# Weights stored in HBM as the chunks that are loaded, one contiguous 16 KB row per partition

### Which function is being tuned?

```python
mod = silu(c) @ w_ada + b_ada                  # (B, 6*1024)
sh1, sc1, g1, sh2, sc2, g2 = split(mod, 6)
u = rmsnorm(h, norm1_w) * (1 + sc1) + sh1
q, k, v, og, cb, cc, cx, ga, gb = split(u @ w_in)            # w_in 1024 x 8192
y_ret  = (silu(og) * groupnorm(retention(rot(q), rot(k), v))) @ w_ret_out
y_conv = (cb * causal_conv(cc * cx, conv_w)) @ w_conv_out
h = h + g1 * ((sigmoid(ga) * y_ret + sigmoid(gb) * y_conv) @ w_o)
u2 = rmsnorm(h, norm2_w) * (1 + sc2) + sh2
h = h + g2 * (square(relu(u2 @ w_ff1)) @ w_ff2)              # 4096 hidden
return rmsnorm(h, final_norm_w)
```

### What does the change do?

On the host, every weight matrix is rearranged into its chunks: each chunk is [128, 4096] f32, and row p holds, side by side, all that partition p gets of this chunk (8 pieces of 512 columns, or 4 of 1024 for the first four). The DMA then reads one row of 16 KB in HBM per partition and writes one of 8 KB. The order of the loads, the slots, the semaphores, the values in SBUF and all matmuls stay as they were.

```diff
-    w_ada = din("w_ada", [1024, 6144])
+    w_ada = din("w_ada", [12, 128, 4096])
...
-    w_in = din("w_in", [1024, 8192])
-    w_ro = din("w_ro", [1024, 1024])
...
+    w_in = din("w_in", [16, 128, 4096])
+    w_ro = din("w_ro", [2, 128, 4096])
...
         def wchunk(m, r0, c0):
-            return m[r0:r0 + 1024, c0:c0 + 512].rearrange("(kc p) n -> p kc n", p=128)
+            i = r0 // 1024 * 2 + c0 // 512
+            return m[i:i + 1, :, :].rearrange("a p n -> p (a n)")
 
         def ada(v, n):
-            return wchunk(w_ada, 0, v * 1024 + n * 512)
+
+            i = 4 + 2 * (2, 4, 3, 5).index(v) + n
+            return w_ada[i:i + 1, :, :].rearrange("a p n -> p (a n)")
 
         def adak(v, kh):
-            return w_ada[kh * 512:(kh + 1) * 512, v * 1024:(v + 1) * 1024].rearrange("(kc p) n -> p kc n", p=128)
+            i = 2 * (1 - v) + kh
+            return w_ada[i:i + 1, :, :].rearrange("a p n -> p (a n)")
...
-                    dst = ring[slot_of[c]][:, :, :]
-                    if c < 4:
-                        dst = dst.rearrange("p (kc a) n -> p kc (a n)", a=2)
+                    dst = ring[slot_of[c]][:, :, :].rearrange("p k n -> p (k n)")
                     pool.dma_start(out=dst, in_=chunks[c]).then_inc(wl[slot_of[c]], 16)
...
+def pack(m):
+
+    r, c = m.shape[0] // 1024, m.shape[1] // 512
+    a = m.reshape(r, 8, 128, c, 512).transpose(0, 3, 2, 1, 4)
+    return np.ascontiguousarray(a.reshape(r * c, 128, 4096))
+
+
+def pack_ada(m):
+    rows = [m[kh * 512:(kh + 1) * 512, v * 1024:(v + 1) * 1024].reshape(4, 128, 1024).transpose(1, 0, 2).reshape(1, 128, 4096)
+            for v in (1, 0) for kh in range(2)]
+    cols = [pack(m[:, v * 1024:(v + 1) * 1024]) for v in (2, 4, 3, 5)]
+    return np.ascontiguousarray(np.concatenate(rows + cols))
```

More of the change, by code:

```diff
@@ L62, in build_program @@
     gnw_d = din("gnw_rep", [128, 1024])
-    w_in = din("w_in", [1024, 8192])
-    w_ro = din("w_ro", [1024, 1024])
[L65 to L68, removed]
+    w_in = din("w_in", [16, 128, 4096])
+    w_ro = din("w_ro", [2, 128, 4096])
+    w_co = din("w_co", [2, 128, 4096])
+    w_o = din("w_o", [2, 128, 4096])
+    w_ff1 = din("w_ff1", [8, 128, 4096])
+    w_ff2 = din("w_ff2", [8, 128, 4096])
     convw_d = din("convw", [128, 24])
@@ L1920, in make_in_maps @@
     shared = dict(
-        w_ada=f32(inputs["w_ada"][0]),
+        w_ada=pack_ada(f32(inputs["w_ada"][0])),
         bT=np.ascontiguousarray(f32(inputs["b_ada"][0]).reshape(48, 128).T),
@@ L1924, in make_in_maps @@
         fnw_rep=rep(inputs["final_norm_w"]), gnw_rep=rep(inputs["ret_gn_w"][0]),
-        w_in=f32(inputs["w_in"][0]), w_ro=f32(inputs["w_ret_out"][0]), w_co=f32(inputs["w_conv_out"][0]),
-        w_o=f32(inputs["w_o"][0]), w_ff1=f32(inputs["w_ff1"][0]), w_ff2=f32(inputs["w_ff2"][0]),
+        w_in=pack(f32(inputs["w_in"][0])), w_ro=pack(f32(inputs["w_ret_out"][0])), w_co=pack(f32(inputs["w_conv_out"][0])),
+        w_o=pack(f32(inputs["w_o"][0])), w_ff1=pack(f32(inputs["w_ff1"][0])), w_ff2=pack(f32(inputs["w_ff2"][0])),
         convw=np.ascontiguousarray(f32(inputs["conv_w"][0]).reshape(3, 8, 128).transpose(2, 1, 0).reshape(128, 24)),
```

### What does the profiler show before the change?

The page is one execution under the profiler, slowest core; times in us unless marked ns, Lnnn a source line. Parts: engine busy times, 40 slices in busy tenths (PEclk is TensorE's granted clock), DMA queues, the critical chain, the costliest instruction groups (busy, mean ns, idle before and its releaser), DMA issues.

```text
span 1291.4 us, 18598 instructions; the slowest of 8 cores (1284.6 to 1291.4 us)
## 1 busy us (share of the span) xinstructions
PE 1221.8 (95%) x6352; PEld 584.6 (45%) x6352; DVE 513.5 (40%) x966; ACT 424.7 (33%) x729; POOL 483.9 (37%) x501
## 2 busy tenths in 40 slices
PE   2588999999999999999999999999999999999997
PEld 0244444444444455555444444444444444444444
DVE  5556567776222267776116333510000450000145
ACT  2364443222111157777422222343310123331012
POOL 1368000100100078886644222266640236662012
PEclk8789999999999999999999999999999999999999
DMA  9949900964833310001781223995445459746223
GB/s 170 205 135 219 165 1 1 131 98 66 131 46 53 47 37 2 2 1 34 105 170 53 98 99 71 195 176 91 73 71 93 106 145 188 118 66 97 41 99 123
DMA packets 86157, 123.27 MB, mean 95 GB/s; under 512 B 4656, under 2 KB 69168, under 8 KB 86064
## 3 DMA queue, kind: packets, MB, share of 16 engines
q0 software_dynamic: 67632, 70.26, 38.1%
q1 hardware_dynamic: 16128, 43.69, 10.5%
q10 hardware_dynamic: 2304, 8.13, 1.5%
HBM read 175.54 MB, written 16.78 MB: 149 GB/s over the span
## 4 chain that ended last, share of the span: by engine, by line
PE 85%; DMA 7%; DVE 3%; POOL 2%; issue 2%; ACT 1%; DVEq 0%; SPq 0%; POOLq 0%; ACTq 0%
PE PS L482 81%; DMA ring<-w_in 6%; DMA X<-x_pre 1%; PE PS L883 1%; PE PS L770 1%; PE PS L790 1%; PE PS L781 1%; PE PS L782 1%; POOL ring L1704 0%; PE PS L551 0%; POOL Z L1728 0%; PE PS L746 0%; POOL rstd L1709 0%; PE PS L757 0%; PE PS L743 0%
## 5 line engine op out<-in xcount | busy, mean ns | idle before, releaser
L482 PE MATMUL PS<-X,ring 128*128 128x512 bf16 x2560 | 568.7, 380 | 6.0 <-ACT scr L1136 4.5
L482 PEld LDWEIGHTS PS<-X,ring 128*128 128x128 bf16 x2560 | 250.0, 98 | 305.8 <-issue 10.8
L482 PE MATMUL PS<-ring,Z 128*128 128x512 bf16 (+1 forms) x912 | 205.1, 379 | 5.6 <-DMA ring<-w_in 2.8
L482 PEld LDWEIGHTS PS<-ring,Z 128*128 128x128 bf16 x912 | 89.3, 99 | 110.4 <-issue 12.2
L1656 DVE TENSOR_TENSOR AR<-PS,G_t 128x512 f32<-128x512 f32 x16 | 11.1, 692 | 294.9 <-PE PS L482 294.9
L482 PE MATMUL PS<-Y,ring 128*128 128x512 bf16 x512 | 123.2, 386 | 5.1 <-DVE Y L1463 2.8
L1234 ACT ACTIVATE scr<-PS 128x512 f32<-128x512 f32 x128 | 76.3, 598 | 140.7 <-PE PS L482 130.8
L482 PE MATMUL PS<-ring,X 128*128 128x512 bf16 x512 | 117.8, 379 | 0.9 <-DVE AR L1514 0.2
L482 PE MATMUL PS<-ring,Y 128*128 128x512 bf16 (+1 forms) x528 | 113.6, 373 | 0.0
L1846 POOL TENSOR_TENSOR Z<-scr 128x512 bf16<-128x512 f32 x64 | 66.4, 1041 | 38.8 <-ACT scr L1234 38.7
L1846 POOL TENSOR_TENSOR Y<-scr 128x512 bf16<-128x512 f32 x64 | 66.7, 1042 | 36.8 <-ACT scr L1234 36.6
(11 more groups left out here) (182 smaller groups left out, 1332.2 us busy)
## 6 DMA issues: line engine op xcount, KB each, us to landing
ring<-w_ff POOLq DMA_DIRECT2D x32, 1024.0 KB, 8.9
ring<-w_in POOLq DMA_DIRECT2D x17, 1024.0 KB, 22.8
ring<-w_ada POOLq DMA_DIRECT2D x12, 1024.0 KB, 12.9
scr<-x_main SPq DMA_DIRECT2D x23, 512.0 KB, 8.3
scr<-h1s SPq DMA_DIRECT2D x32, 256.0 KB, 4.0
y<-scr ACTq DMA_DIRECT2D x15, 512.0 KB, 4.2
h1s<-scr SPq DMA_DIRECT2D x12, 512.0 KB, 6.6
scr<-x_pre SPq DMA_DIRECT2D x8, 512.0 KB, 13.5
```

The lines of the kernel that those rows point to most:

```text
L482: return pe.matmul(out, lhsT, rhs, start=k == 0, stop=k == last)
```

### What were the times without the change?

| | before |
|---|---|
| median of 3 runs | 1293.6 us (1292.42 to 1294.44) |
| the profiled execution | 1292.94 us |
| its span on the slowest core | 1291.4 us |
| PE / DVE / ACT / POOL busy | 1221.8 / 513.5 / 424.7 / 483.9 us |
| weight queue (q0) | 67632 packets, 70.26 MB written, 38.1% of 16 engines' span |
| SyncE's queue (q1) | 16128 packets, 43.69 MB, 10.5% |
| HBM read / written | 175.54 / 16.78 MB |

### What did the forecast say?

The prediction took the start to be bound by the chain of waits for the first five weight loads. Saving 4.5 us there plus 0.5 us of later ring waits gave 1293.6 - 5 = 1288.6 us, range 1280 to 1296.

### Faster or slower?

Run time went up by 1.0%.

The change makes the kernel slower: 1306.8 us (median of 4 runs, 1306.59 to 1307.42) against 1293.2 us (1292.42 to 1294.44), a ratio of 1.0105 with a 95% interval of 1.0087 to 1.0123. The profiled execution took 1307.04 us and its slowest core spans 1305.4 us, 14.0 us more than before. The median core spans 1303.9 us against 1287.6, 16.4 more: before, the slowest core stood 3.8 us above the median, now 1.5.

The account below looks back on a forecast made before the run.

Parts of the forecast that it names:

- past 150 us faster weights would buy almost nothing: Past 150 us TensorE is busy nearly throughout, so faster weight loads were to gain almost nothing there.
- The 3.8 us of TensorE's waits for `w_in`: TensorE's waits for ring loads, taken as lying past 150 us and as 3.8 us in all.
- the 0.5 us to be won later: Part of the ring waits left after the start, expected to save 0.5 us.
- The step that failed: At the start, whatever the five first loads save, nearly the whole kernel saves, as the next inputs wait for the fifth.
- 4.5 were forecast: Saving taken for the first five weight loads at the start: 4.5 us of the 5 us total.
- large packets move the start's bytes faster: In the first five loads, 16 KB rows were to cut load time, by 3.2 to over 10 us.
- a sum of 3.2: Saving on the first five loads from fitting a fixed cost per packet: 4 x 0.5 + 1.2 = 3.2 us.
- a bound of over 10: Start's saving in us if weight loads rose from about 18 GB/s per engine to the 26 GB/s of 4 KB stores.
- 6.4 at 16 KB and 6.9 at 4 KB: Time in us per early weight load: 6.4 estimated with 16 KB packets, 6.9 the mean spacing with 4 KB ones.
- a gain of 1.2 us: Saving expected on the fifth load, whose packets were 2 KB: from 7.6 us to 6.4.
- one of its two spacings, 8.2 us: Gap between early 4 KB loads, 25.28 to 33.45 us, taken as no longer shared with the first inputs.
- the strongest way to the other side: At 104 to 140 us, turns by packet make inputs late: 8 us lost, about 1297 us; chance of slower 0.14.

### Why was the prediction wrong?

The main cause of the measured slowdown: in the first 40 us the weight loads and the first input loads share the same 16 DMA engines, and the two queues moved their packets one for one. With weight packets of 16 KB the inputs' queue was starved, the first tile was squared at 42.1 us in place of 19.2, and TensorE began its key matmuls (the first work that needs both an input tile and the fifth load) 15.6 us later (medians of the eight cores). With the same layout but gaps that keep the packets at 2 and 4 KB, the kernel took 1290.5 us where the kernel before took 1291.2; with the change it took 1306.8 where the kernel before took 1293.2.

Point by point:

- That past 150 us faster weights would buy almost nothing held. The weight queue's share of the engines fell from 38.1% to 32.5% of the span for the same 70.26 MB, and from 50.8% to 42.8% between 1000 and 1200 us, and no time came back from there: with the first five loads in small packets and the other 62 in large ones the kernel took 1292.8 us, 1.6 more than before. The 3.8 us of TensorE's waits for `w_in` that the prediction put past 150 us were the whole span's, and both lay ahead of it: 2.8 us at the key matmuls and 0.9 at 140 us. So the 0.5 us to be won later had at most this 0.9 to come from; the lateness shrank by 0.8 us between the key matmuls and the first matmul of the convolution, at 139 us of the kernel before (median core).

- The step that failed: what the five first loads save, nearly the whole kernel should save, since the next inputs are issued when the fifth has landed. SyncE did issue the next inputs at 42.1 us in place of 46.8, 4.6 us earlier, where 4.5 were forecast. But the step treated the four inputs already under way as if they would arrive as before. Their 2.1 MB became the last to arrive instead of the first. The eight later inputs into `X` did not even start earlier, for they also wait for the sine table (53.3 us in place of 47.7 on the profiled cores).

- That large packets move the start's bytes faster failed too, and the 4.6 us against 4.5 (a figure taken between a sum of 3.2 and a bound of over 10) are luck. In the first 40 us the weight queue wrote 4.51 MB before and 5.23 MB after, the other queue 2.24 and 0.67 MB; read bytes are twice the first plus the second, 11.3 MB before and 11.1 MB after. The fifth load came earlier because it went ahead of the inputs, not because the engines carried more. Where no input competed (four of the five loads held until the inputs had landed) a load with 16 KB packets took 6.7 us and one with 4 KB packets 6.4 (median core). The forecast had 6.4 at 16 KB and 6.9 at 4 KB, a gain of 0.5 for each of four loads; the runs show none. For the fifth load, with 2 KB packets before, it had a gain of 1.2 us, and there 1.1 were measured. The 6.9 was too high because one of its two spacings, 8.2 us, was not free of the inputs as the prediction took it to be: in 25.3 to 33.4 us their queue moved 228 packets and 0.31 MB. In the other, 5.7 us, it moved none.

- That queues which take turns by packet would make inputs beside weights land late, with 8 us lost and about 1297 us, was named as the strongest way to the other side. It is what happened, but at another place and with about twice the loss. It was put at 104 to 140 us, where the shares of both queues looked high (75.9% and 29.8%); there nothing was lost: the lateness is 15.6 us at the first key matmul and 14.8 at the convolution. The first stretch is worse, because ahead of the input tiles the same queue has to bring six small tables: in 10 to 23 us, 275 packets of it carried 0.06 MB, about 200 bytes each, and each of them took turns with a weight packet that read 16 KB and held its engine for 0.73 us. In 0 to 47 us of the kernel before that queue moved 1584 packets, of which 512 (4 x 128 rows of 4 KB) are the four tiles and the other 1072 hold at most 256 bytes each. The five weight loads are now 720 packets in all. At one for one they are nearly used up before the tiles get through: by 40 us the weight queue had moved 707 packets and the inputs' queue 1007, only 137 of them of 4 KB. So the tiles had to wait until the weights were nearly all in.

  The rule that the trace shows is also stated in the Trainium skill, "DMA: Bandwidth & Descriptors", section "Queues, rings and completion order": each engine goes round robin between the queue rows that have work, and changes only at the end of a packet. The trace agrees at all three sizes: 690 to 695 packets before, 479 to 483 with 8 KB, 274 to 275 with 16 KB. On the same page of the Trainium skill, the table of "SWDGE vs HWDGE vs iDMA" calls a packet of at most 4096 B preferable and names the packet as the boundary for a change of queue. Here, with packets of 8 KB in the first five loads in place of 4 and 2 KB, the key matmuls already began 2.7 us later (49.6 us in place of 47.0, median core).

- The order of work behind the late data was not priced. VectorE has the second half of the sine arguments (7 operations, 6.6 us with the gaps) between the variance and the scaling of the first tiles. Before, it ran there from 23.5 to 30.0 us, while TensorE still waited for weight loads. With the inputs last, it stood in the way: it ran from 45.5 to 52.0 us, and TensorE had nothing to do but wait for the scaled tiles behind it. With that half moved ahead of the variance the scaling followed the variance after 1.2 us in place of 6.6, the key matmuls started 6.8 us earlier (1.5 of them because the inputs landed earlier) and its two fastest runs of four took 1298.9 and 1300.5 us, where the kernel before took 1291.3 beside it: 8.4 us above in place of 13.6.

- The end was not looked at. GpSimd's closing drain (the instruction ahead of its closing barrier) took 6.1 us in all five kernels whose later loads have 16 KB rows, and 1.4 us in all three whose loads have only small pieces. It adds 1.7 us to the path: it ends at 1305.2 us, and the last of the other engines, SyncE, was done with its stores at 1303.5.

Summed on the median core: 15.6 us at the key matmuls, 0.9 us regained after it, 1.7 us at the end, 16.4 us in the span. On the slowest core, which sets the time, it is 14.0 us, since the slowest core before stood 3.8 us above the median and the slowest of the change only 1.5.

### What carries over to other kernels?

Larger packets are not free for whoever shares the engines: when two queues are busy, ask how many packets the small one needs and what each will wait for, small tables included, and put those ahead or keep the bulk loads in packets of the same size as the urgent ones. A load that comes sooner in a stretch where the DMA engines are full has displaced another one, so look up who needs that one, and what stands behind its wait in the in-order engines. And compare the bytes moved in the stretch, not the time of one load, before calling a layout faster.

### What did the hardware show that was not expected?

- In 10 to 23 us the two queues' packet counts agreed within about 1%, whatever the packets held: 690 and 695 (1.37 and 1.47 MB), 479 and 483 (1.83 and 0.51 MB), 274 and 275 (1.98 and 0.06 MB) for weight packets of 4, 8 and 16 KB. The median weight packet took 0.17, 0.32 and 0.73 us there.
- Packets of 16 KB in place of 2 and 4 KB used about 14% less engine time for the same bytes (38.1% to 32.5% of the span), yet a 1 MB load with nothing beside it took 6.7 us with 16 KB packets and 6.4 with 4 KB ones (median core). GpSimd's issue of a load took 0.53 to 0.59 us in place of 0.88 to 0.94.
- The closing DRAIN of GpSimd took 6132 to 6137 ns against 1400 to 1402 ns, with the same number of loads, the last of them issued 87 us before the drain starts (1212.4 and 1299.0 us with the change). It goes with the form of the loads, not with the first five, and it is the same on every core that was read. Why it is longer stays open.
